# Borders between the sub-layers of a two-layer decoder trunk: how X is turned, when the next products may begin, and where the FFN gate is applied

## The edit

- `turn_x` turns X for the FFN, for w_in of layer 1 and for the router: tiles 0 to 2 as soon as tile 2 is normalised, tile 3 behind that.
- The FFN's gate products, w_in and the router wait for the split chunk that they read.
- The FFN gate (1 + gate2 of layer 0) is kept as columns (GCOL) and multiplied in as each FFN part is added to ACC; the layer norm behind the FFN adds ALPHA times X directly out of PSUM, in one operation on each half.
- The two column sums of the modulation move ahead of the last down product, and their taking and four rest units move into it.
- Thirty products of zeros stand between the turning of ACC and that of X.

```diff
@@ mod_reduce, mod_take: piece 5 becomes columns
-            if q % 3 == 2:
+            if q % 3 == 2 and q != 5:
...
+            if q == 5:
+                ins = eng.tensor_scalar(GCOL[:, :], PS[:, bank, 0:DC], 1.0, None, ADD)
@@ ln_dve
             def gated(i):
                 m = 4 * n + i
                 ready(i)
+                if n == 1:
+                    for h in range(2):
+                        half = slice(512 * h, 512 * h + 512)
+                        eng.scalar_tensor_tensor(out=X[:, i, half], in0=X[:, i, half], scalar=ALPHA, in1=PS[:, 2 * i + h, :],
+                                                 op0=MUL, op1=ADD).then_inc(ln_bn, 1)
+                    return
...
-                eng.wait_ge(ln_bn, 5 * m + 1)
-                eng.scalar_tensor_tensor(out=X[:, i, :], in0=X[:, i, :], scalar=ALPHA, in1=t[:, :],
-                                         op0=MUL, op1=ADD).then_inc(ln_bn, 1)
+                if n != 1:
+                    eng.wait_ge(ln_bn, 5 * m + 1)
+                    eng.scalar_tensor_tensor(out=X[:, i, :], in0=X[:, i, :], scalar=ALPHA, in1=t[:, :],
+                                             op0=MUL, op1=ADD).then_inc(ln_bn, 1)
@@ new
+        def turn_x(eng, n):
+            if n == 1:
+                eng.wait_ge(ln_bn, 5 * 4 + 2)
+                for _ in range(30):
+                    eng.matmul(PS[:, 0, :], ZERO[:, 0:P], ZERO[:, :], start=True, stop=True)
+            eng.wait_ge(ln_bn, 5 * (4 * n + TC - 1) + 2)
+            eng.wait_ge(ln_n, 4 * n + TC - 1)
+            for k in range(DC):
+                for i in range(TC - 1):
+                    eng.transpose(PS[:, k, i * P:(i + 1) * P], X[:, i, k * P:(k + 1) * P], ident)
+            eng.wait_ge(ln_n, 4 * n + TC)
+            for k in range(DC):
+                i = TC - 1
+                eng.transpose(PS[:, k, i * P:(i + 1) * P], X[:, i, k * P:(k + 1) * P], ident).then_inc(te_t, 1)
@@ swi_pe
                             for kk in range(4):
                                 k, o = 4 * half + kk, kk * 256 + fc * P
+                                if first and w == 0 and fc == 0:
+                                    eng.wait_ge(te_l, TE["h2", 0] + k + 1)
...
+            eng.wait_ge(hm_done, FFN_G)
+            mod_reduce(eng, 6, 2)
+            mod_reduce(eng, 7, 3)
             down(sw.G - 1, lambda j: sw.last(j - 4))
@@ swi_dve
-                    eng.tensor_tensor(ACC[:, dc, :], ACC[:, dc, :], PS[:, 4 + dc % 4, :], ADD).then_inc(dtaken, 1)
+                    eng.scalar_tensor_tensor(out=ACC[:, dc, :], in0=PS[:, 4 + dc % 4, :], scalar=GCOL[:, dc:dc + 1],
+                                             in1=ACC[:, dc, :], op0=MUL, op1=ADD).then_inc(dtaken, 1)
+                    between(dc)
...
             low_h(sw.G - 1)
-            take_down(sw.G - 1)
+            for j in range(2):
+                rest_unit(eng, BASE[1] + j, 0)
+            mod_take(eng, 6, 2)
+            mod_take(eng, 7, 3)
+            norm_cols(eng, 1)
+            take_down(sw.G - 1, lambda dc: rest_unit(eng, BASE[1] + 2 + dc // 2, 0) if dc in (1, 3) else None)
@@ vector, layer 1: the same rest units, takings and norm_cols are gone from here
-                    ln_dve(dv, 1, lambda i: ((slice(0, D), PS[:, 2 * i:2 * i + 2, :].rearrange("p a b -> p (a b)")),), lambda i: dv.wait_ge(sem("ffn_t"), i + 1))
+                    ln_dve(dv, 1, None, lambda i: dv.wait_ge(sem("ffn_t"), i + 1))
@@ tensor, w_in
-                    pe.wait_ge(ln_n, 8)
-                for k in range(DC):
-                    te_transposes(pe, TE["h1", l] + k, k, [X[:, i, k * P:(k + 1) * P] for i in range(TC)])
-                pe.wait_ge(te_l, TE["h1", l] + 8)
+                    turn_x(pe, 1)
+                else:
+                    for k in range(DC):
+                        te_transposes(pe, TE["h1", 0] + k, k, [X[:, i, k * P:(k + 1) * P] for i in range(TC)])
...
                         for i in range(TC):
+                            if c == 0 and u == 0:
+                                pe.wait_ge(te_a, TE["h1", l] + i + 1)
...
                                 k = 2 * u + kk
+                                if c == 0 and i == 0:
+                                    pe.wait_ge(te_l, TE["h1", l] + k + 1)
@@ tensor, behind w_o
-                pe.wait_ge(ln_n, 8 * l + 4)
-                for k in range(DC):
-                    te_transposes(pe, TE["h2", l] + k, k, [X[:, i, k * P:(k + 1) * P] for i in range(TC)])
-                pe.wait_ge(te_l, TE["h2", l] + 8)
+                turn_x(pe, 2 * l)
...
             for k in range(DC):
+                pe.wait_ge(te_l, TE["h2", 1] + max(k, 2) + 1)
```

More of the change, by code:

```diff
@@ L79, in program @@
         GB = at("GB", [P, 2, D], fp32)
+        GCOL = at("GCOL", [P, DC], fp32)
         ident = CST[:, C_ID:C_ID + P]
@@ L389, in mod_take @@
             eng.wait_ge(mod_red, q + 1)
-            if s % 3 == 2:
+            if q == 5:
+                ins = eng.tensor_scalar(GCOL[:, :], PS[:, bank, 0:DC], 1.0, None, ADD)
+            elif s % 3 == 2:
                 ins = eng.tensor_scalar(GB[:, s // 3, :], PS[:, bank:bank + 2, :], 1.0, None, ADD)
@@ L866, in swi_dve @@
         def swi_dve(eng, sw):
+            eng.wait_ge(mod_out, 6)
             def product(g):
@@ L875, in low_h, with take_down @@
                 eng.tensor_tensor(HAL[:, :, :], SIL[:, :, :], HAH[:, :, :].bitcast(fp32), SUB).then_inc(hl_done, 1)
-            def take_down(g):
+            def take_down(g, between=lambda dc: None):
                 for dc in range(DC):
                     eng.wait_ge(dpart, DC * (sw.gb + g) + dc + 1)
-                    eng.tensor_tensor(ACC[:, dc, :], ACC[:, dc, :], PS[:, 4 + dc % 4, :], ADD).then_inc(dtaken, 1)
+                    eng.scalar_tensor_tensor(out=ACC[:, dc, :], in0=PS[:, 4 + dc % 4, :], scalar=GCOL[:, dc:dc + 1],
+                                             in1=ACC[:, dc, :], op0=MUL, op1=ADD).then_inc(dtaken, 1)
+                    between(dc)
             def body(g, first):
@@ L1877, in _ @@
                 if l:
-                    pe.wait_ge(hm_done, FFN_G)
-                    mod_reduce(pe, 6, 2)
-                    mod_reduce(pe, 7, 3)
                     pe.wait_ge(acc_done, 1)
```

## The computation

```python
# T = 512 tokens, D = 1024, float32; ALPHA = (2 * DEPTH) ** 0.25; DEPTH = 2
for layer in range(2):
    mod = silu(c) @ w_mod[layer] + b_mod[layer]
    shift1, scale1, gate1, shift2, scale2, gate2 = split(mod, 6)
    h = x * (1.0 + scale1) + shift1
    y = hybrid_mixer(h, w_in[layer], ...)             # h @ w_in first, w_o last
    x = layer_norm(ALPHA * x + (1.0 + gate1) * y, ln1_g[layer], ln1_b[layer])
    h = x * (1.0 + scale2) + shift2
    if layer == 0:
        y = (silu(h @ wg) * (h @ wu)) @ wd             # dense FFN, D_FF = 2816
    else:
        y = moe(h, router_w, ...)                      # top 2 of 8 experts
    x = layer_norm(ALPHA * x + (1.0 + gate2) * y, ln2_g[layer], ln2_b[layer])
```

## Baseline

| quantity | value |
|---|---|
| median of three runs | 2727.8 us (2720.72 to 2734.36) |
| profiled execution: time, span | 2724.5 us, 2722.7 us |
| PE, DVE, ACT, POOL busy | 88%, 61%, 44%, 10% |
| granted clock, mean | 0.938 |
| first border: last w_o product, then first FFN product | about 368 us, 386.04 us |
| second border: last FFN sum into ACC, then first w_in product of layer 1 | 765.16 us, 800.10 us |
| third border: last tile normalised, then first router product | 1120.39 us, 1132.35 us |
| time of one 128x128 by 128x512 product, back to back | 0.227 us; 0.427 us at the start of the FFN |

### Profiler output for the unedited kernel

One profiled execution on the slowest core, in us unless ns is written; L12 is line 12 of the kernel. 1 busy time (PEld: TensorE's weight loads), 2 busy tenths in 40 slices (PEclk: granted clock), 3 DMA queues, 4 the chain that ended last, 5 costly groups with the idle time before them and its releaser, 6 DMA issues. The chain is left out here.

```text
span 2722.7 us, 34318 instructions
## 1 busy us (share of the span) xinstructions
PE 2392.3 (88%) x12126; PEld 2037.5 (75%) x12127; DVE 1669.4 (61%) x1901; ACT 1208.2 (44%) x1644; POOL 280.0 (10%) x290
## 2 busy tenths in 40 slices
PE   4989989999969799669999899959999996999991
PEld 4767768888757677558787699958998985878781
DVE  6545666644375456659898855542334434989894
ACT  2235632222132255257777744432222223778772
POOL 1130038500012300010000000000000000000004
PEclk9988989999989899879999999979999997999996
DMA  8526225433236202179999966642333324999993
GB/s 335 203 81 256 86 69 183 134 93 93 62 111 242 86 32 72 53 266 371 365 356 384 342 187 196 196 126 79 108 108 101 100 93 147 370 349 383 352 373 116
DMA packets 231584, 521.27 MB, mean 191 GB/s; under 512 B 18093, under 2 KB 43795, under 8 KB 231441
## 3 DMA queue, kind: packets, MB, share of 16 engines
q1 hardware_dynamic: 211248, 448.47, 47.7%
q0 software_dynamic: 19648, 69.00, 7.3%
q10 hardware_dynamic: 544, 2.10, 0.2%
HBM read 488.05 MB, written 29.36 MB: 190 GB/s over the span
## 5 line engine op out<-in xcount | busy, mean ns | idle before, releaser
L192 DVE TENSOR_TENSOR WL<-RAW,WH 128x1024 fp32r<-128x1024 f32 (+1 forms) x802 | 993.1, 1258 | 474.6 <-ACT WH L186 444.9
L186 ACT CAST WH<-RAW 128x1024 fp32r<-128x1024 f32 (+1 forms) x802 | 828.9, 1050 | 772.9 <-PE PS L1085 272.6
L1085 PE MATMUL PS<-HTH,WH 128*128 128x224 f32 (+1 forms) x896 | 290.7, 324 | 15.2 <-DVE HTL L225 7.0
L1085 PE MATMUL PS<-HTH,WL 128*128 128x224 f32 (+1 forms) x896 | 289.6, 323 | 0.0
L1085 PE MATMUL PS<-HTL,WH 128*128 128x224 f32 (+1 forms) x896 | 289.3, 323 | 0.0
L925 PE MATMUL PS<-WH,HTH 128*128 128x512 f32 x672 | 267.7, 398 | 17.2 <-PEq L294 11.0
L925 PE MATMUL PS<-WH,HTL 128*128 128x512 f32 x672 | 263.8, 392 | 0.0
L925 PE MATMUL PS<-WL,HTH 128*128 128x512 f32 x672 | 263.2, 392 | 0.0
L1085 PEld LDWEIGHTS PS<-HTH,WH 128*128 128x128 f32 x896 | 172.3, 192 | 25.4 <-issue 18.0
L1085 PEld LDWEIGHTS PS<-HTL,WH 128*128 128x128 f32 x896 | 172.3, 192 | 7.7
L1085 PEld LDWEIGHTS PS<-HTH,WL 128*128 128x128 f32 x896 | 172.3, 192 | 7.6
(11 more groups left out here) (277 smaller groups left out, 4212.5 us busy)
## 6 DMA issues: line engine op xcount, KB each, us to landing
RAW<-in_exp_w_gate SPq DMA_DIRECT2D x224, 512.0 KB, 5.3
RAW<-in_exp_w_up SPq DMA_DIRECT2D x224, 512.0 KB, 5.2
RAW<-in_exp_w_down SPq DMA_DIRECT2D x224, 512.0 KB, 5.1
MODW<-in_w_mod POOLq DMA_DIRECT2D x80, 512.0 KB, 5.6
RAW<-in_w_in SPq DMA_DIRECT2D x32, 512.0 KB, 6.9
expert_rows<-ZERO SPq DMA_DIRECT2D x4, 4096.0 KB, 27.6
RAW<-in_ffn_w_gate SPq DMA_DIRECT2D x22, 512.0 KB, 4.0
RAW<-in_ffn_w_up SPq DMA_DIRECT2D x22, 512.0 KB, 3.7
```

Source lines behind the costliest of these rows:

```text
L186: eng.copy(WH[s][:, 0:n], RAW[s][:, 0:n]).then_inc(rounded, 1)
L192: eng.tensor_tensor(WL[s][:, 0:n], RAW[s][:, 0:n], WH[s][:, 0:n].bitcast(fp32), SUB).then_inc(split, 1)
L1085: ins = eng.matmul(o, wt[s][:, f:f + P], xt[:, k, 0:N], start=(k == 0 and j == 0 and (not small or fc % 2 == 0)), stop=(k == DC - 1 and j ...
```

## On the chip

New time over old: 0.9933, so faster.

| quantity | before | after |
|---|---|---|
| median, us (six runs each) | 2727.87 | 2705.97 (2702.74 to 2710.88) |
| ratio, 95% interval | | 0.9933, 0.9916 to 0.9951 |
| profiled execution: time, span, us | 2724.5, 2722.7 | 2702.74, 2700.9 |
| mean granted clock | 0.938 | 0.940 |

The ratio is a gain of 18.3 us (2727.87 x 0.0067), with an interval of 13.4 to 22.9 us; the medians lie 21.9 us apart. 2713 us was forecast, with a range of 2703 to 2722.

What follows compares the result with a forecast made beforehand. At three borders TensorE idles behind a chain of DVE and ACT, so its earlier start counts, and whether DVE keeps up. Terms 7 + 8 - 0.5, about 15 us, gave 2713 us, range 2703 to 2722.

Steps and rivals of the forecast that it cites:

- second border: Layer norm behind layer 0's FFN, into layer 1's w_in: about 8 us gained, 6.7 from DVE's chain plus about 1.5 from TensorE's end.
- First border: Layer norm ahead of layer 0's FFN: products begin at about 378.6 instead of 386.04 us, about 7 us gained.
- Layer norm behind the FFN, last tile and splitting 6.7 us earlier: Between FFN and w_in: last tile normalised near 782 instead of 789.4 us, first chunk to ACT near 784 instead of 790.6.
- w_in 14 us earlier, most of it handed back: Layer 1's w_in begins near 786 instead of 800.1 us, but its second column block waits for DVE's affine work and row sums.
- Third border: Before the router: its products overlap the splitting, but routing waits for DVE until 1146.4 us; nothing gained, perhaps 0.5 us lost.
- The way to the other side: Slow zero products hold up the turning, slowed DVE stalls the FFN's first groups; 2730 us results; slower given 0.04.

## Afterwards

### Why the prediction was right in its sum, and which of its terms were not

The kernel became faster by 18.3 us (interval 13.4 to 22.9); 15 us were forecast, 2713 us against 2705.97. The main cause is two earlier starts of TensorE behind chains of DVE and ACT: the first FFN product comes 7.3 us sooner behind the layer norm of the mixer (27.37 to 20.03 us), and the layer norm behind the FFN hands over its first split chunk 7.4 us sooner (26.29 to 18.89 us). With the FFN's chunk waits undone alone, 6.3 us of gain were left; the kernel before with those waits alone gained 9.5 us; the changed kernel without chunk waits in FFN and w_in gained 13.3 us. All three intervals lie clear of zero. What the shorter layer norm, the moved column sums and the turning by tile are worth each at the second border was not taken apart.

- **First border, 7 us, by starting the FFN on the first split chunk.** Measured 7.34 us. The reason was incomplete: I took DVE's split chain as the only thing that the first product waits for, and put no price on the turns. In the kernel before with chunk waits alone the first product still stood behind 32 turns and began 2.0 us later than in the changed kernel. What counts beside the first split chunk is the end of all turns, not their first.
- **Layer norm behind the FFN, last tile and splitting 6.7 us earlier.** Measured 7.4 us, and 9.1 us in three other traces, in which the 24 turns took 2.81 us instead of 4.46; the mechanism was right, and a tile took 2.85 us where I gave 3.15.
- **w_in 14 us earlier, most of it handed back, because the second block waits for DVE's affine work and row sums.** Counted from the last sum into ACC, w_in began 14.8 us earlier, and TensorE then stood idle for 7.25 us ahead of the products of ones. Making w_in wait for all chunks moved its start by 7.35 us and the taking of GB hardly at all (33.87 us behind the first split chunk, and 35.35 us with the FFN's waits put back too, against 34.72 us). With the affine work done behind the second block's row sums it was 25.41 us, and that kernel took 2697.3 us. The mechanism is shown from both sides.
- **The net of the second border, 8 us: the term that failed.** It was 6.7 us for DVE's chain and 1.5 us for TensorE's own end, and both came: counted from the last sum into ACC, DVE's row sums ended 7.05 us earlier, and the products of ones followed at once. What I put at nothing was the clock. The idle time that the early start made was followed by a granted clock of 0.50, the lower level of 1.2 GHz, from 797 to 802 us. The products of ones took 3.78 us instead of 1.88, so the taking of GB came 6.6 us earlier, and the second block took 29.08 us instead of 26.19. The second border brought 3.7 us net by the traces (7.4 - 0.8 - 2.9), and 6.5 us in a second trace with the same code there (the FFN's waits put back), whose turning ran faster. The slow second block stands in all three traces with the long idle time (29.02 to 29.08 us); without it, with the affine work moved, it took 26.46 us. A late start of w_in didn't do away with the low clock each time: the second block took 26.20 us in one trace and 27.80 us in another.
- **Third border, 0.5 us lost, as the routing waits for DVE.** The stretch from the first gate product of that layer norm to the first expert product became 1.2 us longer. The sign was right, and the routing did wait for DVE, though the router products started 4.1 us earlier. But the loss came from the turning, which I hadn't priced: tile 3's turns stand behind 24 others, which took 5.35 us or more at a granted clock of 0.62 (1095 to 1104 us), so the first split chunk came 1.1 us later. In the two traces in which they took 2.81 us (granted clock 0.99 and 1.00) the chunk came 0.8 us earlier than before, and the stretch was 0.7 to 0.8 us shorter than before.
- **The way to the other side** (zero products at the slow pace, FFN's first groups stalled) didn't come about: the zero products took 7.07 us and ended near 758.2, 2 us ahead of the tile that the turning waits for (my earliest end for them was a slip: 30 x 0.227 us from 771.5 gives 778.3, not 780), and TensorE's waits in the FFN added no more than 1.2 us at its start.
- **Left out of the sum.** The FFN itself took 376.30 us instead of 379.12; in the five other traces of the changed FFN it took 376.46 once and 378.3 to 378.6 four times, so 0.5 to 2.8 us less. But the FFN of the kernel before, with chunk waits alone, took 377.69 us, so that none of this is shown to be the change's. Taking the FFN gate as columns cost DVE 0.17 us instead of 1.23 in the first layer's w_in. That this saved time isn't shown: from there to the first normalised tile the kernel before with chunk waits alone took 198.6 us, with the old taking, and the new one 198.9 to 199.1 us in five traces.

The traced terms make 7.34 + 2.8 + 3.7 - 0.3 - 1.2 = 12.3 us, just under the measured interval, and the three that were forecast make 9.8 us where I gave 14.5. So that the time came out as forecast is in part luck. In the traces 8.2 us more lie ahead of the first border, and that stretch varies with nearly the same code: up to the first normalised tile the changed code took 350.45, 352.88, 359.43, 353.71, 350.02 and 353.21 us in six traces. The kernel before took 358.67 us, and 352.72 us with the FFN's chunk waits, which lie behind that mark. The granted clock between 176 and 216 us was 0.57 in the trace of the kernel before and 0.54 in the one of 359.43 us (w_in made to wait); in the six others it was 0.70, that of the kernel before with the FFN's chunk waits among them. In those two traces the stretch from the taking of the FFN gate to the first normalised tile was 203.5 and 203.8 us, in the six others 198.6 to 199.1 us. So 4.7 of the 8.2 us stand in a stretch that ran at the lower clock in the one trace of the kernel before. Whether the change shifts those odds isn't settled. The kernel before also took less in later runs, 2722.3 and 2722.05 us in median against 2727.87, so the 18.3 us may be somewhat high.

The low clock behind idle time agrees with the Trainium skill, TensorE: Matmul & The Clock Gate, Part 1, which says that a hardware monitor halves the array's clock once TensorE has been idle.

### What to carry to other kernels

An earlier start of the busiest engine is worth only what the next wait of that engine leaves of it: before the waits are split up, add up the other engine's work between this start and the next value it must deliver. Here 9.6 us of affine work that nobody yet needed stood in that place, and moving it was worth more (10.3 us by the trace) than the early w_in products, which brought nothing. An early start that ends in a long idle time can cost as much as a late one or more, since the clock falls in it; a late start has its own pause, and the clock was low behind that too (0.50 and 0.70 in the first 5 us, in two traces). And judge small changes by stretches cut at the same marks, in more than one trace: whole times of one kernel spread by up to 17.5 us here, and the same stretch by 5 us with the clock.

### What the runs showed of the hardware

Turns of a 128x128 tile took from 0.12 to 0.22 us each, in the same place of nearly the same program: 24 in 2.81 us, 4.46 us or, without the zero products, 5.35 us. The windows of granted clock around the turning of X at the second border show the level with it. Changed kernel:

```profile
755.00:760.00 5.00, 3.19 (x15) 2.30 (x13) 4.86 (x14) 2.74 (x3) 0.00 (x0) 1.00 0.00 0
760.00:766.00 6.00, 5.35 (x32) 5.14 (x32) 0.86 (x4) 2.72 (x5) 3.15 (x7) 0.72 0.12 19
```

And the changed kernel without chunk waits, where the 24 turns took 2.81 us (columns: stretch, length, busy time and count of PE, weight loads, DVE, ACT, POOL, then granted clock, DMA share, GB/s):

```profile
767.00:771.00 4.00, 3.51 (x16) 2.58 (x14) 3.90 (x11) 1.69 (x3) 0.00 (x0) 1.00 0.00 0
771.00:777.00 6.00, 3.68 (x32) 3.48 (x32) 2.46 (x8) 4.22 (x5) 2.13 (x6) 1.00 0.00 0
```

Both followed the same thirty zero products in 7.07 us. The full clock, 2.4 GHz, lasted through the turns in one and fell in the other, so the zero products made a fast turning likely and not certain: it was 2.81 us in three traces of five. The Trainium skill, TensorE: Matmul & The Clock Gate, Part 4, says that the full rate doesn't engage for transposes, as they don't count as busy in the same way. The measurement differs, and decides: here turns ran at a granted clock of 1.00 when products had gone before, and at 0.62 (765 to 773 us) without them, after more than 8 us of idle time.

The idle time's price stands in these windows of the changed kernel, around the products of ones. The clock was still at 0.57 behind them:

```profile
789.00:797.00 8.00, 0.74 (x3) 0.43 (x2) 5.37 (x5) 4.18 (x10) 3.78 (x7) 0.68 0.88 304
797.00:802.00 5.00, 3.35 (x4) 0.74 (x3) 1.61 (x2) 0.00 (x0) 0.34 (x1) 0.50 0.66 232
802.00:810.00 8.00, 7.20 (x19) 5.65 (x20) 7.79 (x7) 0.00 (x0) 2.24 (x5) 0.57 0.72 200
```
